# An encoder layer on eight cores: memory attention normalized from an SBUF copy, layer-norm affine step on two engines

**Profile.** The page is one execution under the profiler, slowest core; times in us unless marked ns, Lnnn a source line. Parts: engine busy times, 40 slices in busy tenths (PEclk is TensorE's granted clock), DMA queues, the critical chain, the costliest instruction groups (busy, mean ns, idle before and its releaser), DMA issues.

```text
span 2163.3 us, 22998 instructions; the slowest of 8 cores (2143.6 to 2163.3 us)
## 1 busy us (share of the span) xinstructions
PE 1465.4 (68%) x7648; PEld 761.0 (35%) x7648; DVE 931.8 (43%) x1662; ACT 813.0 (38%) x1637; POOL 473.8 (22%) x422
## 2 busy tenths in 40 slices
PE   1459666653574565546375599993564999999992
PEld 1324445531342233223133244441232444444440
DVE  2200444426435346265103222222773366566588
ACT  4923555535555555546233122221342311111113
POOL 0005220014214224132100133332552000000017
PEclk9999555576585585675585699996886999999996
DMA  4242000011010010000310332215113322222103
GB/s 106 78 81 54 9 10 1 1 25 25 1 25 1 1 25 1 1 1 1 59 20 0 44 41 30 40 23 117 49 49 61 57 40 40 40 40 40 20 20 136
DMA packets 47893, 76.21 MB, mean 35 GB/s; under 512 B 2080, under 2 KB 35232, under 8 KB 47648
## 3 DMA queue, kind: packets, MB, share of 16 engines
q0 software_dynamic: 37568, 39.85, 12.4%
q1 hardware_dynamic: 10208, 34.90, 5.2%
HBM read 106.20 MB, written 8.39 MB: 53 GB/s over the span
## 4 chain that ended last, share of the span: by engine, by line
PE 52%; ACT 17%; DVE 12%; issue 8%; DMA 6%; POOL 4%; DVEq 0%; ACTq 0%; POOLq 0%; SPq 0%
PE pp L1146 10%; PE pp L1163 9%; PE pp L539 8%; PE pp L1034 8%; PE pp L1038 4%; ACT big L639 4%; POOL big L394 3%; PE pp L1091 2%; ACT big L515 2%; PE pp L454 2%; DVE big L635 2%; ACT big L824 1%; DMA big<-w_out 1%; DVE big L754 1%; PE pp L589 1%
## 5 line engine op out<-in xcount | busy, mean ns | idle before, releaser
L1146 PE MATMUL pp<-big 128*128 128x512 bf16 x1024 | 224.9, 382 | 17.6 <-DMA big<-w_ff 17.6
L1163 PE MATMUL pp<-big 128*128 128x512 bf16 x1024 | 227.4, 384 | 12.4 <-DVE big L1173 12.4
L539 PE MATMUL pp<-big 128*128 128x512 bf16 x768 | 177.9, 395 | 46.4 <-DMA big<-w_na 24.5
L1152 ACT ACTIVATE big<-pp 128x512 f32<-128x512 f32 x128 | 76.5, 598 | 330.9 <-PE pp L1146 329.2
L1034 PE MATMUL pp<-big 128*128 128x512 bf16 x768 | 183.1, 382 | 15.5 <-DMA big<-w_mb 15.5
L635 DVE TENSOR_TENSOR big<-pp,big 128x640 f32<-128x640 f32 (+1 forms) x128 | 93.4, 785 | 214.7 <-PE pp L629 214.7
L1173 DVE TENSOR_TENSOR big<-pp,big 128x512 f32<-128x512 f32 x224 | 153.5, 687 | 30.5 <-PE pp L1163 20.5
L1154 DVE TENSOR_TENSOR big<-pp,big 128x512 bf16<-128x512 f32 x128 | 88.5, 692 | 161.1 <-ACT big L1152 161.1
L1146 PEld LDWEIGHTS pp<-big 128*128 128x128 bf16 x1024 | 100.7, 98 | 140.8 <-DMA big<-w_ff 18.0
L1163 PEld LDWEIGHTS pp<-big 128*128 128x128 bf16 x1024 | 100.3, 99 | 137.8 <-DVE big L1173 18.2
L1043 ACT ACTIVATE big<-pp 128x512 f32<-128x512 f32 x96 | 57.4, 598 | 206.2 <-PE pp L1034 188.5
(11 more groups left out here) (124 smaller groups left out, 2330.8 us busy)
## 6 DMA issues: line engine op xcount, KB each, us to landing
big<-x SPq DMA_DIRECT2D x32, 512.0 KB, 4.3
big<-w_ff POOLq DMA_DIRECT2D x16, 1024.0 KB, 12.5
y<-big SPq DMA_DIRECT2D x16, 512.0 KB, 2.6
big<-w_mg POOLq DMA_DIRECT2D x8, 768.0 KB, 7.6
big<-w_hg POOLq DMA_DIRECT2D x4, 1280.0 KB, 11.6
big<-nab SPq DMA_DIRECT2D x8, 448.0 KB, 4.0
big<-lnp SPq DMA_DIRECT2D x6, 512.0 KB, 7.0
big<-w_na POOLq DMA_DIRECT2D x3, 1024.0 KB, 17.7
```

The source lines that it names most:

```text
L539: S.op("pe", lambda e: [e.matmul(out=bank(bk), lhsT=W[:, kc, c0:c0 + 128], rhs=rT[:, kc, tb * 512:(tb + 1) * 512], start=(kc == 0), stop=( ...
L1146: S.op("pe", lambda e: [e.matmul(out=bank(bk), lhsT=w1[s][:, kc, fb * 128:(fb + 1) * 128], rhs=x1T[:, kc, tb * 512:(tb + 1) * 512], start= ...
L1163: S.op("pe", lambda e: [e.matmul(out=bank(bk), lhsT=hT[s][:, fb, i * 128:(i + 1) * 128], rhs=w2[s][:, fb, hf * 512:(hf + 1) * 512], start= ...
```

**Old kernel.**

- median of three runs: 2284.71 us (2309.19, 2165.69, 2284.71)
- the profiled execution, its own time: 2164.89 us
- span in the profile, slowest core: 2163.3 us (cores 2143.6 to 2163.3)
- TensorE busy: 1465.4 us, 68% of the span
- VectorE busy: 931.8 us, 43%
- ScalarE busy: 813.0 us, 38%
- GpSimd busy: 473.8 us, 22%
- mean granted TensorE clock: 0.788
- stage 0 to 117 us: ScalarE, VectorE busy: 80.92 us, 26.91 us
- 1119 to 1208 us: ScalarE, VectorE, TensorE busy: 31.53 us, 33.21 us, 47.29 us

**Reference program.**

```python
x = layer_norm(x, ln_emb_g, ln_emb_b)          # x: (2048, 1024) a core
proj = x @ w_in
y_na  = neighbourhood_attention(...)            # 8 heads of 64
y_hg  = hgrn2_bidirectional(...)                # 4 heads of 128
# memory attention: q (2048, 4 heads, 128), mem (256, 1024)
k, v = split(mem @ w_mem_kv)
s = einsum('bshd,bmhd->bhsm', q, k) * 128**-0.5
y_mem = einsum('bhsm,bmhd->bshd', softmax(s), v)
merged = sum_b sigmoid(gate_b) * (y_b @ w_branch_b)
x = layer_norm(ALPHA*x + merged @ w_out)
x = layer_norm(ALPHA*x + relu(x @ w_ff1)**2 @ w_ff2)
```

**Change tried.** Two edits. In the first stage, of the four pieces of each PSUM bank the first and third are still written to x0T by ScalarE; the second and fourth are written by VectorE. In memory attention two heads share a PSUM bank, ScalarE copies each pair to a new SBUF tile of four heads, and VectorE takes one reciprocal of four columns and makes one multiplication of 128x512 for each tile; the tiles of a block run as streams, two at a time, entering two steps apart.

```diff
--- before.py
+++ after.py
@@ -512,10 +512,17 @@
                 yield
                 for q in range(4):
                     kc = half * 4 + q
-                    S.op("act", lambda e: e.activation(out=x0T[:, kc, i * 128:(i + 1) * 128],
-                                                       in_=bank(bk)[:, q * 128:(q + 1) * 128], func=AF.Identity,
-                                                       scale=lnpT[:, kc:kc + 1], bias=lnpT[:, 8 + kc:9 + kc]),
-                         reads=[bankB[bk], constB], writes=[x0TB])
+                    if q % 2 == 0:
+                        S.op("act", lambda e: e.activation(out=x0T[:, kc, i * 128:(i + 1) * 128],
+                                                           in_=bank(bk)[:, q * 128:(q + 1) * 128], func=AF.Identity,
+                                                           scale=lnpT[:, kc:kc + 1], bias=lnpT[:, 8 + kc:9 + kc]),
+                             reads=[bankB[bk], constB], writes=[x0TB])
+                    else:
+                        S.op("dve", lambda e: e.tensor_scalar(out=x0T[:, kc, i * 128:(i + 1) * 128],
+                                                              in0=bank(bk)[:, q * 128:(q + 1) * 128],
+                                                              scalar1=lnpT[:, kc:kc + 1], scalar2=lnpT[:, 8 + kc:9 + kc],
+                                                              op0=ALU.mult, op1=ALU.add),
+                             reads=[bankB[bk], constB], writes=[x0TB])
                     yield
 
         run_streams([p0_stream(i) for i in range(NT)], NS0, skew=3)
@@ -924,6 +931,8 @@
         qmT = ph.alloc([128, 4, T], BF16)
         pm = [ph.alloc([128, 8, 512], BF16) for _ in range(2)]
         ystm = [ph.alloc([128, 512], F32) for _ in range(2)]
+        ysraw = [ph.alloc([128, 4, 130], F32) for _ in range(2)]
+        ysrawB = [Buf("ysraw0"), Buf("ysraw1")]
         memB = Buf("mem")
         mD = [S.dsem("mem0"), S.dsem("mem1")]
         pmB = [Buf("pm0"), Buf("pm1")]
@@ -977,25 +986,38 @@
                          reads=[memB], writes=[bankB[bk]])
                     S.op("act", lambda e: e.activation(out=pm[ps_][:, hd * 2 + mc, :], in_=bank(bk), func=AF.Exp,
                                                        scale=mscale), reads=[bankB[bk]], writes=[pmB[ps_]])
-            for q in range(4):
-                i = tb * 4 + q
+            def mem_unit(i):
+                q = i % 4
                 ys = i % 2
-                for hd in range(4):
-                    ob = next_bank(4, 8)
-                    S.op("pe", lambda e: [e.matmul(out=bank(ob)[:, 0:130],
-                                                   lhsT=pm[ps_][:, hd * 2 + mc, q * 128:(q + 1) * 128],
-                                                   rhs=vma[:, mc, hd, :], start=(mc == 0), stop=(mc == 1))
-                                          for mc in range(2)], reads=[pmB[ps_], memB], writes=[bankB[ob]])
-                    rc = rec_s[hd]
-                    S.op("dve", lambda e: e.reciprocal(out=rc[:, 1:2], in_=bank(ob)[:, 128:129]),
-                         reads=[bankB[ob], ystmB[ys]], writes=[ystmB[ys]])
-                    S.op("dve", lambda e: e.tensor_scalar(out=ystm[ys][:, hd * 128:(hd + 1) * 128],
-                                                          in0=bank(ob)[:, 0:128], scalar1=rc[:, 1:2], scalar2=None,
-                                                          op0=ALU.mult), reads=[bankB[ob], ystmB[ys]], writes=[ystmB[ys]])
+                obs_ = [next_bank(4, 8), next_bank(4, 8)]
+                for pr in range(2):
+                    S.op("pe", lambda e: [e.matmul(out=bank(obs_[pr])[:, hh * 130:(hh + 1) * 130],
+                                                   lhsT=pm[ps_][:, (pr * 2 + hh) * 2 + mc, q * 128:(q + 1) * 128],
+                                                   rhs=vma[:, mc, pr * 2 + hh, :], start=(mc == 0), stop=(mc == 1))
+                                          for hh in range(2) for mc in range(2)],
+                         reads=[pmB[ps_], memB], writes=[bankB[obs_[pr]]])
+                    yield
+                    S.op("act", lambda e: e.activation(out=ysraw[ys][:, pr * 2:pr * 2 + 2, :],
+                                                       in_=bank(obs_[pr])[:, 0:260].rearrange("p (h d) -> p h d", h=2),
+                                                       func=AF.Copy), reads=[bankB[obs_[pr]]], writes=[ysrawB[ys]])
+                    yield
+                rc = rec_s[ys]
+                S.op("dve", lambda e: e.reciprocal(out=rc[:, 0:4].rearrange("p (h o) -> p h o", o=1),
+                                                   in_=ysraw[ys][:, :, 128:129]),
+                     reads=[ysrawB[ys]], writes=[ystmB[ys]])
+                yield
+                S.op("dve", lambda e: e.tensor_tensor(out=ystm[ys].rearrange("p (h d) -> p h d", h=4),
+                                                      in0=ysraw[ys][:, :, 0:128],
+                                                      in1=rc[:, 0:4].rearrange("p (h o) -> p h o", o=1)
+                                                      .to_broadcast([128, 4, 128]), op=ALU.mult),
+                     reads=[ysrawB[ys], ystmB[ys]], writes=[ystmB[ys]])
+                yield
                 srcs = [ystm[ys][:, k * 128:(k + 1) * 128] for k in range(4)]
-                transpose_tile_to(srcs, ystmB[ys],
-                                  lambda bap: (y_memT[:, 0:4, i * 128:(i + 1) * 128],
-                                               bap.rearrange("p (a b) -> p a b", a=4)), yTB)
+                yield from transpose_gen(srcs, ystmB[ys],
+                                         lambda bap: (y_memT[:, 0:4, i * 128:(i + 1) * 128],
+                                                      bap.rearrange("p (a b) -> p a b", a=4)), yTB)
+
+            run_streams([mem_unit(tb * 4 + q) for q in range(4)], 2, skew=2)
         if dbg == "y_memT":
             dump([y_memT[:, kc, 0:T] for kc in range(4)])
 
```

**Estimate beforehand.** Memory attention was taken as bound by a chain through three engines: four blocks save about 6 us each, 24 in all, and the first stage nothing. From 2165 us, the likeliest time was 2142 us, range 2120 to 2163.

**Outcome.** The edit saved 1.4% of the run time.

| | before | after |
|---|---|---|
| median of all timed runs | 2167.13 us | 2136.55 us |
| ratio after to before | 1 | 0.9864, 95% interval [0.9851, 0.9878] |
| the profiled execution, its own time | 2164.89 us | 2136.55 us |
| span in the profile, slowest core | 2163.3 us (core 5) | 2135.0 us (core 0) |
| ScalarE busy, VectorE busy | 813.0, 931.8 us | 794.9, 935.8 us |

The kernel became 1.36% faster, about 29 us. Medians are of all timed runs (ten of the kernel before, not only the three shown at the start), and ratios leave out the runs in which one die ran at a lower clock, as it did in two of those three. The slowest core is another one in each profile, so stages are compared on core 0, whose first piece of x0T is written at 33.5 us before and at 33.6 us after.

What follows compares the result with a forecast made beforehand.

Steps and rivals of the forecast that it cites:

- a pair of tiles: Memory attention: two overlapping tiles with batched normalization take 4.5 us against 7.9; a block saves about 6 us, four save 24.
- products and handoffs: Memory attention, per pair of tiles: 0.45 us for products and 0.25 us for handoffs between engines.
- the two copies: Memory attention, per pair of tiles: two ScalarE copies add 0.9 us, each copy under 0.6 us.
- the two normalizations: Memory attention, per pair: two normalizations, each one reciprocal and one 128x512 multiply on VectorE, add 1.8 us.
- the last transposes: Memory attention, per pair of tiles: the final transposes on TensorE add 1.1 us.
- The tail of a block: Memory attention: 0.8 us for the tail of each block, counted besides the 4.5 us of a pair.
- The first stage: x0T pieces split between ScalarE and VectorE stay strictly serial: 21 us for four tiles, no gain, give or take 8 us.
- 13 of pieces: First stage, four tiles: serial pieces take 13 us, ScalarE's 458 ns each, VectorE's perhaps 351 ns.
- handoffs and stalls: First stage, four tiles: 1 us of handoffs; normalizations and statistics stall the other engine's next piece some 0.9 us each, 7 us.
- The way to the other side: First stage: no other work overlaps the pieces, it grows by 26 us and eats the gain; time 2168 us.

**Why the prediction was right.**

The main cause of the 29 us is in memory attention. There ScalarE writes eight tiles of exponentials in a burst for each block of 512 tokens, and the time from one burst to the next fell from 20.85 to 14.70 us in the first block and by about as much in the others, because two tiles of 128 tokens are in flight and each needs much less of VectorE. With the memory-attention edit alone the kernel was 23 us faster (2138.2 us against 2161.1).

- **A chain through three engines binds memory attention, and both halves of the edit are needed.** The prediction had a pair of tiles go from 7.9 us to 4.5 and a block save 6 us, four blocks 24. Measured: 4.36 us a pair, 6.15 us for the first block, 25.4 us for the stage on core 0 and 24.7 on the mean of the eight cores. Neither half gives it alone. With the batched multiplication but one tile at a time the kernel took 2162.4 us against 2161.1, no gain that the time shows (0.9 us a block in the trace): ScalarE's copies stand in the tile's path in place of the saved VectorE work. With two tiles at a time but head by head it took 2152.1 us against 2163.1, 11 us less: VectorE's work for a pair, 4.5 of the 6.16 us that a pair takes, then stands in the path in one piece.
- **The terms of the sum were right one by one, so the total is not luck.** In the first pair of tiles, products and handoffs were put at 0.70 us and took 0.65; the two copies at 0.9, and took 0.91; the two normalizations at 1.8, and took 1.77; the last transposes at 1.1, and took 1.03. The tail of a block was put at 0.8 and was 0.9. So the sum has 14.8 us from burst to burst, and 14.70 were measured.
- **The first stage.** The prediction was that nothing would come of it, give or take 8 us, because x0T is a single buffer for the order of the work, and the pieces stay one strict chain across two in-order queues. Measured: 3 us less, in the whole change and with the edit of the first stage alone (2158.4 us against 2161.1). For four tiles the prediction had 21 us: 13 of pieces, 1 of handoffs and 7 of stalls. They took 19.9: 13.8 of pieces, since VectorE's took 407 ns and not the 351 that was assumed from the scaling with one per-partition operand, and 6.1 of handoffs and stalls together, against 8. That the strict order is what holds the stage was shown by keeping the order inside each PSUM bank alone: the pieces then took 66.8 us instead of 79.0, and the kernel 2120.9 us against 2163.1. How much of that is due to waits between the engines, and how much to each engine's wait for its own last piece, stays open.
- **The size.** 2142 us was forecast against 2165, a gain of 23 us, and 29 were measured. The largest part of the missing 6 us is the first stage, for which the sum had zero: on the mean of the eight cores it became 3.8 us shorter, measured from its first transposition to the first product of neighbourhood attention. Memory attention gave about 1 us more than the sum had. The rest is no larger than the scatter of stages without any change. On core 0, for instance, the stretch from the first product of the merge to that of the output projection took 280.1 us before and 282.8 after.
- **The way to the other side**, that none of the other work would overlap the pieces and the first stage would grow by 26 us, did not come about. On core 0 the two engines together were busy for 93.8 us in the 79.5 us of the pieces, so statistics and normalizations of one engine ran in part while the other had the piece, and the stage went from 82.2 to 79.0 us.

**What to carry to other kernels.**

When a tile's path goes through several engines in turn, making one engine's part cheaper can gain next to nothing, as it did here with one tile at a time, above all if a copy on another engine buys it. Work out the path of one tile and that of a pair of tiles in flight, term by term, and change both the overlap and the largest term. When work is moved from a full engine to an idle one, look at what the order of the work hangs on: a buffer that stands for a whole tensor turns independent writes into a strict chain over both queues. Here an order inside each PSUM bank was enough, and was worth four times as much as the move itself.

**What the runs showed of the hardware.**

- A ScalarE write out of PSUM of 128x128 with per-partition scale and bias takes 455 to 458 ns, longer than a plain copy of twice as many columns (128x260 in 387 ns). On VectorE a 128x128 piece with two per-partition operands and bf16 output took 407 ns, against 351 ns with one and float output. In neither case was it tried which of the differences costs the time.
- Short ScalarE instructions can overlap a little when none waits for the one before. In a row of seven pieces of the kernel before, each waiting for the last, all seven took 3.41 us, more than seven times their 458 ns. Where only pieces out of one bank wait for each other, four took 1.66 us, less than four times their mean of 451 ns. That the wait is the cause is argued from this, and was not tried by itself. The two rows, of the kernel before (core 5) and of the one with order inside a bank (core 2):

```profile
59.69 3.41 ACT L515 ACTIVATE big<-pp,big 128x128 bf16<-128x128 f32 x7
```

```profile
59.86 1.66 ACT L517 ACTIVATE big<-pp,big 128x128 bf16<-128x128 f32 x4 [0.57 <-PE pp L509]
```

- In memory attention the mean granted TensorE clock was 0.59 of full speed before (core 5, 1119 to 1205 us) and 0.69 after (core 0, 1114 to 1175 us), both between its two levels of 1.2 and 2.4 GHz. TensorE was busy for 55% of the stretch before and for 66% after. One of the four products that transpose a tile took 387 ns on the mean instead of 434; with the batched multiplication and one tile at a time it took 429 ns. The clock has only a small part in the gain: after the change the first block, at a mean clock of 0.61, took 14.70 us, and the third, at 0.72, took 14.45.
